# Attention's first three groups of scores, sigmoids and scans placed inside the last group of the input projection

## The diff under test

The last projection group (group 6, steps 57 to 65) uses banks 5, 6 and 4 from its third step on. After its fourth step the scores of attention groups 0 and 1 are computed, after its sixth those of group 2, with their sigmoids and scans; GpSimd's part stays behind the projection's last step. The high part of group 6's weights moves from a place of its own to the place of group 5's low part; it waits, chunk by chunk, for group 5's last step.

```diff
-                             ("x_high", r_m, KC * (TOK + DEC)), ("wout_high", r_sq, KC * 512), ("win_high", r_b + 4352, 4096),
-                             ("win_high_6", r_b + 8960, 4096)], F32R)
+                             ("x_high", r_m, KC * (TOK + DEC)), ("wout_high", r_sq, KC * 512), ("win_high", r_b + 4352, 4096)], F32R)
+        projected_6 = named([("win_high_6", r_w + 4096, 4096)], F32R)
...
+        EARLY = 3
+        LATE_BANKS = STEPS_BEFORE[6] + 2
+
+        def step_bank(k):
+
+            return k % 3 if k < LATE_BANKS else (5, 6, 4)[(k - LATE_BANKS) % 3]
...
             events.append(("proj", k))
+            early_at = {LATE_BANKS + 1: (0, 1), LATE_BANKS + 3: (2,)}
+            for early in early_at.get(k, ()):
+                events.append(("early", early))
...
# TensorE, in proj(k); bank(k % 3) is bank(step_bank(k)) there and in all that reads a step
+                if LATE_BANKS <= k < LATE_BANKS + 3:
+                    pe.wait_ge(s_rtc, TILES)
...
# TensorE, in the loop over events (qk(s) itself is unchanged, only defined earlier)
+                elif ev[0] == "early":
+                    if ev[1] == 0:
+                        for n in (25, 26):
+                            pe.wait_ge(s_tre, n + 1)
+                        pe.wait_ge(s_freeA, 28 + 2)
+                        pe.wait_ge(s_whole, sample_no(5))
+                    qk(ev[1])
...
-            for n in (25, 26):
-                pe.wait_ge(s_tre, n + 1)
-            pe.wait_ge(s_freeA, 36)
-            pe.wait_ge(s_whole, sample_no(6))
...
# TensorE, attention
-            pe.wait_ge(s_rtc, TILES)
-            qk(0)
+            qk(EARLY)
+            pe.wait_ge(s_freeA, 36)
+            pe.wait_ge(s_whole, sample_no(6))
             for s in range(NG + 3):
                 if 2 <= s < NG + 2:
                     weights_turn(s - 2)
-                if s + 1 < NG:
+                if EARLY < s + 1 < NG:
                     qk(s + 1)
...
# ScalarE, loop over events; the body of sigmoids(s) is that of the attention loop before
+                elif ev[0] == "early":
+                    sigmoids(ev[1])
...
# ScalarE, high part of a weight chunk
-                        elif i == 6:
-                            act.wait_ge(s_ro, 36)
                         elif c < KC - 1:
                             act.wait_ge(s_wfree, 7 * (i - 1) + c + 1)
...
# ScalarE, attention
             for s in range(NG + 4):
-                if s < NG:
...
+                if EARLY <= s < NG:
+                    sigmoids(s)
...
# VectorE, loop over events; the body of scan_group(s) is that of the attention loop before
+                elif ev[0] == "early":
+                    if ev[1] == 0:
+                        dve.wait_ge(s_tre, N_TURN)
+                        step(V.memset(masks[:, 0:384], 0.0))
+                        step(V.tensor_copy(masks[:, 384:512], cst[:, C_MASK:C_MASK + 128]))
+                    scan_group(ev[1])
...
# VectorE, attention
-                if s < NG:
...
+                if EARLY <= s < NG:
+                    scan_group(s)
...
# GpSimd
+            pool.wait_ge(s_proj, NS)
             for s in range(NG):
```

More of the change, by code:

```diff
@@ L273, in stream_step @@
                         for t in (projected_f["win"], projected_s["win_low"])]
-        win_high = [projected_s[n][:].rearrange("p (k n) -> p k n", k=KC) for n in ["win_high"] * 6 + ["win_high_6"]]
+        win_high = [t[:].rearrange("p (k n) -> p k n", k=KC)
+                    for t in [projected_s["win_high"]] * 6 + [projected_6["win_high_6"]]]
         wout_f = projected_f["win"][:].rearrange("p (k n) -> p k n", k=KC)
@@ L551, in proj_parts @@
             t = steps[k][1]
-            return [(bank(k % 3)[0:rows_of(t)], slice(0, 512))]
+            return [(bank(step_bank(k))[0:rows_of(t)], slice(0, 512))]
         def tile_cols(t):
@@ L969, in proj @@
                         c0, cw = Q_CHUNKS[ch]
-                        out = bank(k % 3)[:, 0:cw]
+                        out = bank(step_bank(k))[:, 0:cw]
                         cols, toks = slice(t * P, (t + 1) * P), slice(c0, c0 + cw)
@@ L975, in proj @@
                     elif t == LAST:
-                        out = bank(k % 3)
+                        out = bank(step_bank(k))
                         both = x_high[:, c, SEQ:SEQ + P]
@@ L985, in proj @@
                         rows_high = x_first if k < 2 else x_high
-                        last = split_products(bank(k % 3)[0:rows_of(t), :], rows_high[:, c, rows], x_low[:, c, rows],
+                        last = split_products(bank(step_bank(k))[0:rows_of(t), :], rows_high[:, c, rows], x_low[:, c, rows],
                                               high[:, c, :], low[:, c, :], c == 0, c == KC - 1)
@@ L1117, in qk @@
                 pe_last[0].then_inc(s_qk, 1)
+            for ev in events:
+                if ev[0] == "h_turn":
+                    if ev[1] == 1:
+                        keep_clock(6, 0)
+                        proj(0)
+                    h_turn(ev[1])
+                elif ev[0] == "proj" and ev[1] > 0:
+                    proj(ev[1])
+                elif ev[0] == "early":
[5 more added lines that the diff above has]
+                    qk(ev[1])
+                elif ev[0] == "turn":
+                    turn(*ev[1:])
+                elif ev[0] == "ret_turn":
+                    ret_turn(ev[1])
+                elif ev[0] == "ada":
+                    i = ev[1]
+                    j = 4 + i
+                    pe.wait_ge(s_adaM[ada_of[i]], 16 * ada_nth[i])
+                    if i >= 1:
+                        pe.wait_ge(s_rowo, i)
+                    else:
+                        pe.wait_ge(s_leA, 12)
+                        pe.wait_ge(s_leD, 12)
+                    for c in range(KC):
+                        for q in range(4):
+                            last = mm(bank(5)[32 * q:32 * q + 32, 0:P], silu_wide[:, c, :],
+                                      ada_m[ada_of[i]][:, c, q * P:(q + 1) * P], start=(c == 0), stop=(c == KC - 1))
+                    last.then_inc(s_adaq, 1)
+                elif ev[0] == "ret" and not any(ev[1] in inside for inside in ret_within.values()):
+                    ret(ev[1])
             def bank_free(entry):
@@ L1417, in turned, with sigmoids @@
                     A(dst, b[:, :, 0:r], ACT.Copy).then_inc(s_tre, 1)
+            def sigmoids(s):
+                w, H = width(s), heads(s)
+                z = psum[s % 2][:, 0:H, 0:w]
+                act.wait_ge(s_qk, s + 1)
+                if s >= 3:
+                    act.wait_ge(s_wm, scans[s - 3 + (not groups[s - 3][4])])
+                A(left[:, s % 3, 0:H, 512 - w:512], z, ACT.Sigmoid, scale=-CHUNK_SCALE).then_inc(s_sig, 1)
             for ev in events:
@@ L1432, in _ @@
                         act.wait_ge(s_tr, 18 + t - 1)
-                    A(sample_rows(g), bank(k % 3)[DEC:P], ACT.Copy).then_inc(s_half, 1)
+                    A(sample_rows(g), bank(step_bank(k))[DEC:P], ACT.Copy).then_inc(s_half, 1)
                 elif ev[0] == "proj":
@@ L1439, in _ @@
                     r = rows_of(t)
-                    b = bank(k % 3)
+                    b = bank(step_bank(k))
                     if t == LAST and g in (2, 5, 6):
@@ L1808, in head_stats, with scan_group @@
                 step.n += 1
+            masks = bank(7)
+            def scan_group(s):
+                w = width(s)
+                lo = 512 - w
+                dve.wait_ge(s_sig, s + 1)
+                for a_ in range(heads(s)):
+                    init = 1.0
+                    if not groups[s][3]:
+                        dve.wait_ge(s_scan, scans[s - 1])
+                        pw = 512 - width(s - 1)
+                        init = left[:, (s - 1) % 3, a_, pw:pw + 1]
+                    out = left[:, s % 3, a_, 511:lo - 1:-1] if lo > 0 else left[:, s % 3, a_, 511::-1]
+                    if not groups[s][3]:
+                        floor = masks[:, 0:1].to_broadcast([P, w])
+                    elif groups[s][1] == LAST:
+                        floor = cst[:, C_MASKS + 63:C_MASKS - 1:-1]
+                    else:
+                        floor = masks[:, 511:lo - 1:-1] if lo > 0 else masks[:, 511::-1]
+                    V.tensor_tensor_scan(out, out, floor, init, ALU.mult, ALU.max).then_inc(s_scan, 1)
             for ev in events:
@@ L1816, in _ @@
                     dve.wait_ge(s_half, sample_no(g))
-                    TT(sample_rows(g), sample_rows(g), bank(k % 3)[0:DEC], ALU.add).then_inc(s_whole, 1)
+                    TT(sample_rows(g), sample_rows(g), bank(step_bank(k))[0:DEC], ALU.add).then_inc(s_whole, 1)
                 elif ev[0] == "proj":
@@ L1852, in _ @@
                             dve.wait_ge(s_mr, t - 1)
-                        linear = bank(k % 3)[0:r] if t < LAST else gate_lin[0:r, t % 2]
+                        linear = bank(step_bank(k))[0:r] if t < LAST else gate_lin[0:r, t % 2]
```

(3 more changed lines are left out.)

## The program it belongs to

```python
# D_MODEL 1024, SEQ 1024, DEC_SEQ 64, PAST_LEN 2048, 4 retention heads of 128, 8 attention heads of 64, 16 experts
def trunk(x, c, pos0, ret_state0, past_k, past_v, weights):
    ...
        h = modulate(x, shift, scale)
        ...
        mix, k_l, v_l, r_l = hybrid_mixer(h, pos0, ret_state0[l], kp, vp, w_in[l], ret_norm_g[l], sb_norm_g[l], w_out[l])
        x = layer_norm(DEEPNORM_ALPHA * x + gate * mix, ln_mix_g[l], ln_mix_b[l])
        ...
        ffn = hier_moe(h, w_group[l], b_group[l], w_router[l], b_router[l], w_e_gate[l], w_e_up[l], w_e_down[l])
        x = layer_norm(DEEPNORM_ALPHA * x + gate * ffn, ln_ffn_g[l], ln_ffn_b[l])

def hybrid_mixer(h, pos0, ret_state0, k_past, v_past, w_in, ret_norm_g, sb_norm_g, w_out):
    proj = jnp.einsum('btd,de->bte', h, w_in)
    rq, rk, rv, rg, sq, sk, sv = jnp.split(proj, np.cumsum(sizes)[:-1].tolist(), axis=-1)   # 7 groups of 512 columns
    ...
    if k_past is not None: k_all = jnp.concatenate([k_past, sk], axis=2)                    # likewise the values
    ...
    sb_o = stick_breaking(sq, k_all, v_all, k_all.shape[2] - T)
    ...
    return jnp.einsum('bte,ed->btd', mixed, w_out), sk, sv, ret_state

def stick_breaking(q, k, v, q_offset):
    # A[t,s] = sigmoid(z_ts) * prod_{s<j<t} (1 - sigmoid(z_tj)), z = q.k / sqrt(d), s < t
    ...
```

## Where the time went without the edit

| | |
|---|---|
| time, median of 3 runs | 1340.17 us (1339.19 to 1344.74) |
| the profiled execution: its time, its span | 1338.98 us, 1337.1 us |
| TensorE matmul busy | 1271.5 us, 95% |
| VectorE, ScalarE, GpSimd busy | 746.9, 552.8, 279.5 us |
| share of TensorE in the chain that ended last | 83% |

### One profiled run, no edit

The page is one execution under the profiler, slowest core; times in us unless marked ns, Lnnn a source line. Parts: engine busy times, 40 slices in busy tenths (PEclk is TensorE's granted clock), DMA queues, the critical chain, the costliest instruction groups (busy, mean ns, idle before and its releaser), DMA issues.

```text
span 1337.1 us, 20789 instructions
## 1 busy us (share of the span) xinstructions
PE 1271.5 (95%) x7657; PEld 1003.3 (75%) x7658; DVE 746.9 (56%) x1032; ACT 552.8 (41%) x783; POOL 279.5 (21%) x431
## 2 busy tenths in 40 slices
PE   4999999999999999999999989999999999999994
PEld 2788878998788756666788768888888888888851
DVE  4845233324502166667778784459986342459658
ACT  0512023332213166556534244447775332357522
POOL 0144310002200066766321200000000000000053
PEclk9999999999999999999999989999999999999997
DMA  9953320102111171211523579669999251649774
GB/s 328 349 196 132 129 71 4 61 0 80 63 48 41 51 217 45 53 33 33 167 111 127 188 275 358 222 220 389 398 398 370 99 196 60 248 172 400 284 253 162
DMA packets 140524, 235.09 MB, mean 176 GB/s; under 512 B 58017, under 2 KB 60713, under 8 KB 140457
## 3 DMA queue, kind: packets, MB, share of 16 engines
q1 hardware_dynamic: 130088, 196.91, 41.8%
q0 software_dynamic: 6496, 23.60, 5.2%
q10 hardware_dynamic: 3872, 13.67, 2.5%
HBM read 198.47 MB, written 35.68 MB: 175 GB/s over the span
## 4 chain that ended last, share of the span: by engine, by line
PE 83%; DVE 6%; POOL 4%; issue 3%; DMA 2%; SPq 1%; ACT 1%; POOLq 0%; ACTq 0%; DVEq 0%
PE psum L892 75%; POOL arena L2272 3%; PE psum L1130 2%; DMA arena<-in_w_ada_mix 2%; PE psum L1339 2%; PE psum L1345 1%; DVE arena L2211 1%; DVE arena L2210 1%; PE psum L1011 1%; DVE arena L2203 1%; PE psum L1233 1%; DVE arena L2202 1%; PE psum L942 1%; DVE win_low L1869 0%; DMA arena<-expert_rows,smalls 0%
## 5 line engine op out<-in xcount | busy, mean ns | idle before, releaser
L892 PE MATMUL psum<-arena 128*64 128x128 f32 (+10 forms) x1924 | 170.9, 323 | 22.3 <-DMA arena<-in_w_ada_mix 14.3
L892 PEld LDWEIGHTS psum<-arena 128*64 128x64 f32 (+5 forms) x1924 | 95.9, 134 | 94.8 <-issue 65.7
L892 PE MATMUL psum<-win_high,x_high 128*128 128x512 f32 x416 | 165.9, 399 | 1.1 <-DVE win_low L1869 1.1
L892 PE MATMUL psum<-high,h_high 128*128 128x512 f32 x416 | 162.6, 391 | 2.5 <-DVE h_low L2157 2.5
L892 PE MATMUL psum<-high,h_low 128*128 128x512 f32 x416 | 162.4, 390 | 0.0
L892 PE MATMUL psum<-win_low,x_high 128*128 128x512 f32 (+1 forms) x416 | 161.5, 391 | 0.0
L892 PE MATMUL psum<-win_high,x_low 128*128 128x512 f32 x384 | 149.8, 390 | 0.0
L2152 DVE TENSOR_TENSOR low_even<-raw_even,high 128x2048 fp32r<-128x2048 f32 x48 | 107.9, 2287 | 37.2 <-ACT high L1642 36.7
L2152 DVE TENSOR_TENSOR low_odd<-raw_odd,high 128x2048 fp32r<-128x2048 f32 x48 | 107.8, 2286 | 37.2 <-ACT high L1642 37.2
L1979 DVE TENSOR_TENSOR_SCAN arena<-arena,psum 128x512 f32<-128x512 f32 (+3 forms) x112 | 108.2, 1003 | 18.0 <-ACT arena L1586 17.9
L2272 POOL TENSOR_TENSOR arena<-arena 128x512 f32<-128x512 f32 (+4 forms) x116 | 97.0, 837 | 9.3
(11 more groups left out here) (286 smaller groups left out, 2279.4 us busy)
## 6 DMA issues: line engine op xcount, KB each, us to landing
raw_even<-in_w_e_gate SPq DMA_DIRECT2D x8, 2048.0 KB, 10.7
raw_even<-in_w_e_up SPq DMA_DIRECT2D x8, 2048.0 KB, 16.8
raw_even<-in_w_e_down SPq DMA_DIRECT2D x8, 2048.0 KB, 15.5
raw_odd<-in_w_e_gate SPq DMA_DIRECT2D x8, 2048.0 KB, 10.5
raw_odd<-in_w_e_up SPq DMA_DIRECT2D x8, 2048.0 KB, 16.8
raw_odd<-in_w_e_down SPq DMA_DIRECT2D x8, 2048.0 KB, 15.8
win<-in_w_in SPq DMA_DIRECT2D x7, 2048.0 KB, 8.5
expert_rows<-arena ACTq DMA_DIRECT2D x26, 512.0 KB, 6.3
```

Of the source, the lines that this page charges most:

```text
L892: pe_last[0] = nc.tensor.matmul(*x, **y)
```

## Forecast, written ahead of the run

TensorE, 95% busy, was taken to bound the kernel before and after. Terms 1.3 + 0.8 - 0.7 = 1.4 us more, perhaps 0.3 us back later, gave 1341.2 us, 8 in 10 between 1336.5 and 1345.0.

## Timing with the edit

Run time stayed within half a per cent, up by 0.29%.

The changed kernel takes 1342.72 us (median of 11 runs, 1342.1 to 1345.91) beside 1339.19 us of the kernel before (11 runs, 1336.53 to 1344.74): a ratio of 1.0029, 95% interval 1.002 to 1.0039. It is 3.5 us slower, and the profiled executions differ by as much (spans of 1340.6 and 1337.1 us).

What follows compares the result with a forecast made beforehand.

Steps and rivals of the forecast that it cites:

- the load of the first cached keys: Start of attention: issued only behind the projection's end and the sample's values, this load, not the pipeline, ends the seam.
- the sum, 1.4 us less 0.3 us: Projection to attention: 1.3 + 0.8 - 0.7 = 1.4 us more, perhaps 0.3 us back later.
- the way to be clearly slower: Start of attention: 5 us of standing still lower the granted clock and stretch the attention, 1347.5 us; chance of slower 0.07.
- The scores in the projection: Last projection group: early scores of three groups lengthen the projection by about 1.3 us of work.
- the wait of the first step in the new banks: Last projection group: this step waits for the last turned retention rows to be scaled on VectorE, put at 0.8 us.
- The first turn of cached keys: Start of attention: released by the keys' load 10.5 us after the projection, it moves by 2.1 us to about 475.8.
- The wait was 2.3 us and not 5 us: Start of attention: TensorE waits at the first cached keys for some 5 us instead of 0.26 us.
- The 0.73 us ahead of the next transposes: Behind the first cached keys' turn: GpSimd's weights are ready by then, so this 0.73 us wait goes.

## Afterwards

### Why the prediction was right, and which of its terms were off

The prediction said: no change within 0.5%, 1341.2 us, because the early groups only lengthen the projection and the attention is then held by the load of the first cached keys, which is issued behind the projection's end. Measured were 1342.72 us beside 1339.19 us, a ratio of 1.0029 (1.002 to 1.0039), 3.5 us slower. The forecast and its range hold, and the load that holds the attention is the one named. The size is in part luck: the sum, 1.4 us less 0.3 us, was under a third of the cost, half a per cent is 6.7 us wide, and the forecast was counted from 1340.17 us, the median of three runs, where eleven gave 1339.19 us. The sum also gave the half clock behind the wait nothing, and kept it as the way to be clearly slower.

The main cause of the outcome is that TensorE waits at the first cached keys for their load: 2.29 us after the change, 0.26 us before it. Two edits that leave the early groups in place and take this wait away gave the whole loss back. With the load issued ahead of the store of the sample's values the changed kernel took 1337.69 us (ratio to the kernel before 0.9996, 0.9984 to 1.0008); with the turn of those keys one pass later it took 1339.67 us (0.9999, 0.9987 to 1.0011). Neither interval touches that of the change. The order of the queue alone, in the kernel before, was worth nothing (1.0001, 0.9991 to 1.0012); the later turn was not tried there. The other parts are not the cause: the new banks and the moved weights without early groups took 1340.03 us (1.0004, 0.9993 to 1.0014). And a wait for these keys made in the kernel before, 4.22 us long, cost 6.3 us, with the half clock that followed it. Filling the 2.29 us with dummy products, so that TensorE is busy but the load is as late, gave nothing back that shows: 1343.08 us.

Term by term:

- The scores in the projection, 1.3 us by the prediction, cost 2.2 us: the projection's end moved from 463.20 to 465.93 us, 2.8 us from the 427th microsecond on. Of these, 0.6 us are the wait of the first step in the new banks for the scaled retention rows, which the prediction put at 0.8 us. The two insertions show 0.93 and 0.92 us of products; no row names the other 0.4 us.
- The first turn of cached keys was forecast 10.5 us behind the projection's end, as before, and came 9.0 us behind it, so that it moved by 1.2 us and not by 2.1: the eight loads were issued in 4.49 us instead of 6.07 us. The wait was 2.3 us and not 5 us, since TensorE, too, came there later than reckoned, at 472.65 us, after waits of 0.39 us behind the sample's values and 0.81 us for the first weights, which GpSimd still starts only behind the projection.
- The 0.73 us ahead of the next transposes, which the prediction put down to GpSimd and took off, stayed. GpSimd's weights for them were done near 473.0 us. The transposes at 476.33 us begin just after ScalarE's copy of the turned keys, 475.63 to 476.23 us; they follow that copy in the same way in the kernel before (475.00 and 475.10 us). The kernel has these transposes wait until the bank that held the turned keys is copied out. So the wait is for that copy: a wait for several semaphores, with the wrong one named.
- The clock was the prediction's way to be clearly slower. It did fall: the granted clock is 0.50 for 6.8 us behind the wait, and between the first and the second turn of cached keys the lag grows from 1.23 to 4.21 us, 3.0 us. The Trainium skill, page "TensorE: Matmul & The Clock Gate", section "Terms", puts the cost of a throttled stretch at about its length times the share of pulses that is missing, by estimate 3.4 us here; the trace agrees roughly in this stretch, with 3.0 us. The time from start to end does not show it: with dummy products in the wait the clock stayed at 1.00 and the time from the last projection group to the second pair of heads was 2.9 us shorter, but the kernel took 1343.08 us, ratio 1.0025 against 1.0029. The same pair in the kernel before, with a wait of 4.22 us, gave 1.0048 without and 1.0038 with the products. The price that the prediction gave this way, 1347.5 us, had no working, and even the wait of 4.22 us, with 10 us at half clock behind it, gave less, 1345.92 us.

What stays open is how much of the 3.5 us is the half clock. In the stretch it is the larger part. But keeping the clock up there won at most a little. In the one execution profiled with the dummy products the time was lost again behind the attention, 1.8 us of it at a later wait where the clock fell instead. That is not the rule: over all runs the mean granted clock was 0.9885 with the products, as in the kernel before (0.9884), against 0.9860 without them, so the half clock was gone and the time was still the same. What takes the time in its place is not shown. That the wait for the load, with all that it brings, is the cause does not hang on this.

### What to carry to other kernels

Before work is started early, look for what ends the wait at the place where it would be used. If that is a load whose issue hangs on the end of the stage that the early work lengthens, the load has to move first, or its use has to move behind other work; here either gave 0.3% back. Have a wait confirmed by the times of the instructions that could have released it, for the name beside it may be that of one long done.

### What the runs showed of the hardware

- In the changed kernel a wait of 2.3 us, in a stretch where TensorE was busy 1.31 of 4 us (472 to 476 us), was followed by 6.8 us at the lower clock level; in the kernel before 3.2 us of idle time, spread over 464 to 476 us, were not. But with the order of the load and the store alone changed in the kernel before, the clock of the execution profiled was at 0.50 between 468 and 470 us, though TensorE's longest wait there, 1.60 us ahead of the first scores, was as long as in the kernel before.
- Removing a half clock in one place did not shorten the execution by as much: with dummy products in the wait of 2.29 us the start of attention was 2.9 us shorter and the median not at all; with products in the wait of 4.22 us these were 3.3 us and 0.7 us. The granted clock of the whole execution, averaged over the runs, rose all the same, from 0.9860 to 0.9885 and from 0.9854 to 0.9882.
- Issuing the same eight loads of 128 KB took 6.07, 5.28 and 5.21 us in three kernels without early groups, and 4.23 to 4.50 us in four with them. The eight loads of the cached values right behind them took 4.35 or 4.36 us in all seven. Why was not tried.
